# A hybrid attention and expert block: the token search in two halves, and neighbourhood units taken in pairs on VectorE

**Profile.** How to read it: one execution, slowest core, us unless ns; L and a number is a source line. 1 busy time by engine, 2 the same in 40 slices (tenths; PEclk the granted TensorE clock), 3 DMA queues, 4 the chain that set the end, 5 groups by cost and what they waited for, 6 DMA issues and landing times.

```text
span 1084.3 us, 12396 instructions
## 1 busy us (share of the span) xinstructions
PE 970.4 (89%) x4995; PEld 594.4 (55%) x4995; DVE 443.7 (41%) x757; ACT 312.3 (29%) x573; POOL 36.0 (3%) x30
## 2 busy tenths in 40 slices
PE   5899999987899999999999189999999989899885
PEld 4788776765677888888786033333333333333222
DVE  3621567676574233335431813232323232323224
ACT  4722556554564323233432100101101010000004
POOL 0180000000000000000000000000000000000000
PEclk9999999989999999999999689999999999989998
DMA  9423120212100452322387789999999999999993
GB/s 295 137 79 97 39 79 20 64 40 95 35 28 2 123 144 86 108 87 79 116 337 322 291 318 432 426 426 428 426 429 427 430 426 429 428 430 427 427 424 120
DMA packets 55896, 258.92 MB, mean 239 GB/s; under 512 B 4366, under 2 KB 33451, under 8 KB 43051
## 3 DMA queue, kind: packets, MB, share of 16 engines
q1 hardware_dynamic: 54410, 253.56, 59.2%
q0 software_dynamic: 1152, 4.19, 1.0%
q10 hardware_dynamic: 288, 0.53, 0.2%
HBM read 254.08 MB, written 4.19 MB: 238 GB/s over the span
## 4 chain that ended last, share of the span: by engine, by line
PE 68%; DMA 16%; DVE 8%; ACT 4%; issue 3%; SPq 1%; ACTq 0%; DVEq 0%; POOLq 0%
PE bank L1323 13%; DMA gu_w<-in_w_up 12%; PE bank L1044 10%; PE bank L1045 10%; PE bank L1046 10%; PE bank L1358 8%; DMA down_w<-in_w_down 2%; PE bank L1087 2%; PE bank L1121 2%; PE bank L1078 2%; PE bank L1302 2%; PE bank L1174 1%; PE bank L1175 1%; PE bank L1176 1%; DMA w_raw<-in_w_mem_kv 1%
## 5 line engine op out<-in xcount | busy, mean ns | idle before, releaser
L1323 PE MATMUL bank<-gu_w,xs_t 128*64 128x512 f32 x1024 | 236.1, 608 | 13.1 <-DMA gu_w<-in_w_gate 11.9
L1323 PEld LDWEIGHTS bank<-gu_w,xs_t 128*64 128x64 f32 x1024 | 71.4, 139 | 160.7 <-issue 138.4
L1420 DVE TENSOR_TENSOR w_lo<-w_raw,w_hi 128x2048 fp32r<-128x2048 f32 (+4 forms) x71 | 97.4, 1372 | 144.0 <-ACT w_hi L804 144.0
L1044 PE MATMUL bank<-nt_hi,w_hi 128*128 128x512 f32 x336 | 137.0, 408 | 3.6 <-DVE nt_lo L1580 1.9
L1046 PE MATMUL bank<-nt_hi,w_lo 128*128 128x512 f32 x336 | 132.3, 394 | 0.0
L1045 PE MATMUL bank<-nt_lo,w_hi 128*128 128x512 f32 x336 | 132.2, 394 | 0.0
L1358 PE MATMUL bank<-down_w,hidden_t 128*64 128x512 f32 x464 | 105.3, 604 | 7.8 <-ACT hidden_t L990 5.9
L1674 DVE TENSOR_TENSOR h_tok<-bank,h_tok 128x512 f32<-128x512 f32 x120 | 74.4, 683 | 25.7 <-PE bank L1302 25.7
L804 ACT ACTIVATE w_hi<-w_raw 128x2048 fp32r<-128x2048 f32 (+4 forms) x71 | 80.5, 1137 | 8.9 <-PE bank L1176 7.4
L1044 PEld LDWEIGHTS bank<-nt_hi,w_hi 128*128 128x128 f32 x336 | 63.8, 190 | 22.0 <-issue 8.6
L1046 PEld LDWEIGHTS bank<-nt_hi,w_lo 128*128 128x128 f32 x336 | 63.8, 190 | 13.6
(11 more groups left out here) (259 smaller groups left out, 1358.1 us busy)
## 6 DMA issues: line engine op xcount, KB each, us to landing
gu_w<-in_w_up SPq DMA_DIRECT2D x32, 2048.0 KB, 29.6
gu_w<-in_w_gate SPq DMA_DIRECT2D x31, 2048.0 KB, 28.8
down_w<-in_w_down SPq DMA_DIRECT2D x29, 2048.0 KB, 21.8
w_raw<-in_w_in SPq DMA_DIRECT2D x22, 1024.0 KB, 5.0
w_raw<-in_w_mem_kv SPq DMA_DIRECT2D x4, 1024.0 KB, 9.5
w_raw<-in_w_out SPq DMA_DIRECT2D x4, 1024.0 KB, 5.0
last_down<-in_w_down_last SPq DMA_DIRECT2D x4, 1024.0 KB, 22.5
x_tok<-in_x SPq DMA_DIRECT2D x4, 512.0 KB, 11.6
```

The lines of the kernel that those rows point to most:

```text
L1044: pe.matmul(ps, l_hi, r_hi, start=(k == 0), stop=False)
L1323: last = pe.matmul(bank[m][CAP * hf:CAP * hf + CAP, :], xs_t[:, 4 * c + k, rows], gu_w[i][2 * m + c][:, k, HALF * hf:HALF * hf + HALF], st ...
L1420: dve.tensor_tensor(w_lo[j % 2][:, part], w_raw[j % 2][:, part], w_hi[j % 2][:, part].bitcast(F32), ALU.subtract).then_inc(w_lo_ready, end ...
```

**Old kernel.**

- time, median of three runs: 1087.1 us (1085.57 to 1091.54)
- the profiled execution: its time, its span: 1086.08 us, 1084.3 us
- TensorE busy: 970.4 us, 89% of the span
- VectorE busy: 443.7 us, 41%
- ScalarE busy: 312.3 us, 29%
- granted TensorE clock, mean: 0.967
- HBM, over the span: 238 GB/s

**Computes.**

```python
def neighbourhood_attention(q, k, v, rpb):      # 8 heads of 64, 8 x 64 grid, window 8 x 16
    ...
        logits = logits + bias.transpose(0, 2, 1, 3)[None]
        p = jax.nn.softmax(logits.reshape(b, h, GRID_W, kr * kc), axis=-1)
    ...

def expert_choice_ffn(x, w_router, b_router, w_gate, w_up, w_down):
    cap = EC_FACTOR * s // N_EXPERTS            # 64
    logits = jnp.einsum('bsd,de->bse', x, w_router) + b_router
    aff = jax.nn.softmax(logits, axis=-1)
    g, idx = lax.top_k(aff.transpose(0, 2, 1), cap)
    xs = jax.vmap(lambda xb, ib: xb[ib])(x, idx)
    hg = jnp.einsum('becd,edf->becf', xs, w_gate)
    hu = jnp.einsum('becd,edf->becf', xs, w_up)
    y = jnp.einsum('becf,efd->becd', jax.nn.silu(hg) * hu, w_down)
    y = y * g[..., None]
    return zeros.at[idx].add(y)                 # back to the 512 tokens
```

**Patch.** The search: the affinities are laid out as 64 rows of 256 columns (rows 0 to 15 the first 256 tokens of each expert, rows 32 to 47 the other 256, the rows between them zero), the eight rounds run on 256 columns, and the two sorted lists of 64 are folded into the 64 greatest by comparing entry n of one with entry 63-n of the other. The neighbourhood units: on an even unit VectorE does bias addition and maximum of this unit and the next; on an odd unit it scales this unit and the one before. Before, each step had the maximum of its own unit and the scaling of the one before. The buffers, and what is added to the code:

```diff
--- before.py
+++ after.py
@@ -448,11 +448,17 @@
         hr_tok = at("hr_tok", [P, TB, D], 80 * K)
 
         logit_t = at("logit_t", [N_EXP, S], 196 * K)
-        aff_t = at("aff_t", [N_EXP, S], 198 * K)
+        aff_t = at("aff_t", [CAP, S // 2], 198 * K)
         R = 176 * K
-        aff = at("aff", [P, TB, N_EXP], R)
-        top_v = at("top_v", [N_EXP, P], R + 256)
-        top_i = at("top_i", [N_EXP, CAP], R + 768, U32)
+        aff = at("aff", [P, TB, 2 * N_EXP], R)
+        top_v = at("top_v", [N_EXP, P], R + 512)
+        B = 204 * K + 512
+        half_v = at("half_v", [CAP, CAP], B)
+        half_i = at("half_i", [CAP, CAP], B + 256, U32)
+        half_f = at("half_f", [CAP, CAP], B + 512)
+        other_v = at("other_v", [N_EXP, CAP], B + 768)
+        other_f = at("other_f", [N_EXP, CAP], B + 1024)
+        kept = at("kept", [N_EXP, CAP], B + 1280)
         top_f = at("top_f", [N_EXP, P], R + 1024)
         slot_gain = at("slot_gain", [P, N_EXP], R + 1536)
         slot_id = at("slot_id", [P, N_EXP], R + 1600)
@@ -981,7 +987,7 @@
             act.wait_ge(routed, KB)
             act.activation(logit_t[:], bank[3][0:N_EXP, :], ACT.Copy).then_inc(logit_ready, 1)
             act.wait_ge(soft_in, 1)
-            act.activation(aff[:], aff[:], ACT.Exp).then_inc(soft_exp, 1)
+            act.activation(aff[:, :, 0:N_EXP], aff[:, :, 0:N_EXP], ACT.Exp).then_inc(soft_exp, 1)
             def hidden_units(e):
 
                 act.wait_ge(gate_mm, e + 1)
@@ -1275,8 +1281,8 @@
                 last = pe.transpose(bank[1][:, N_EXP * t:N_EXP * t + N_EXP], logit_t[:, P * t:P * t + P], ident[0:N_EXP, 0:N_EXP])
             last.then_inc(logit_tok, 1)
             pe.wait_ge(aff_ready, 1)
-            for t in range(TB):
-                last = pe.transpose(bank[2][0:N_EXP, P * t:P * t + P], aff[:, t, :], ident[:])
+            for b in range(2):
+                last = pe.transpose(bank[2][0:CAP, P * b:P * b + P], aff[:, 2 * b:2 * b + 2, :].rearrange("p a e -> p (a e)"), ident[:])
             last.then_inc(aff_ps, 1)
             pe.wait_ge(top_ready, 2)
             pe.transpose(bank[3][:, 0:N_EXP], top_v[:], ident[0:N_EXP, 0:N_EXP])
@@ -1545,16 +1551,16 @@
                         probs_out(dve, u, 1)
                     u = unit_at(st)
                     if u is not None:
-                        if UNITS[u][0] != "mla":
+                        if UNITS[u][0] == "mem":
                             greatest(u)
                         elif UNITS[u][3] == 0:
                             greatest(u)
                             greatest(u + 1)
-                    if u is not None and UNITS[u][0] == "mla":
+                    if u is not None and UNITS[u][0] != "mem":
                         if UNITS[u][3] == 1:
                             normalise(u - 1)
                             normalise(u)
-                    elif unit_at(st, NORM_LAG) is not None and UNITS[unit_at(st, NORM_LAG)][0] != "mla":
+                    elif unit_at(st, NORM_LAG) is not None and UNITS[unit_at(st, NORM_LAG)][0] == "mem":
                         normalise(unit_at(st, NORM_LAG))
                     g = group_ending(st, OUT_LAG)
                     if g is not None:
@@ -1623,34 +1629,46 @@
 
             scale_h((0, 1))
 
+            link(dve.memset(aff[:], 0.0))
             dve.wait_ge(bias_in, 16)
             dve.wait_ge(logit_tok, 1)
+            real = aff[:, :, 0:N_EXP]
             for t in range(TB):
-                last = dve.scalar_tensor_tensor(aff[:, t, :], bank[1][:, N_EXP * t:N_EXP * t + N_EXP], stat[:, 20 + t:21 + t], route_b[:],
+                last = dve.scalar_tensor_tensor(aff[:, 2 * (t % 2) + t // 2, 0:N_EXP], bank[1][:, N_EXP * t:N_EXP * t + N_EXP], stat[:, 20 + t:21 + t], route_b[:],
                                                 ALU.mult, ALU.add)
             link(last)
-            link(dve.tensor_reduce(row_stat[:, 0, :], aff[:], AX.X, ALU.max))
-            dve.tensor_tensor(aff[:], aff[:], row_stat[:, 0, :].unsqueeze(2).broadcast_to([P, TB, N_EXP]), ALU.subtract).then_inc(soft_in, 1)
+            link(dve.tensor_reduce(row_stat[:, 0, :], real, AX.X, ALU.max))
+            dve.tensor_tensor(real, real, row_stat[:, 0, :].unsqueeze(2).broadcast_to([P, TB, N_EXP]), ALU.subtract).then_inc(soft_in, 1)
             scale_h((2,))
             dve.wait_ge(soft_exp, 1)
-            link(dve.tensor_reduce(row_stat[:, 1, :], aff[:], AX.X, ALU.add))
+            link(dve.tensor_reduce(row_stat[:, 1, :], real, AX.X, ALU.add))
             link(dve.reciprocal(row_stat[:, 2, :], row_stat[:, 1, :]))
-            dve.tensor_tensor(aff[:], aff[:], row_stat[:, 2, :].unsqueeze(2).broadcast_to([P, TB, N_EXP]), ALU.mult).then_inc(aff_ready, 1)
+            dve.tensor_tensor(real, real, row_stat[:, 2, :].unsqueeze(2).broadcast_to([P, TB, N_EXP]), ALU.mult).then_inc(aff_ready, 1)
             scale_h((3,))
             dve.wait_ge(tok_ready, 1)
             dve.wait_ge(aff_ps, 1)
 
             for r in range(CAP // 8):
-                v8, i8 = top_v[:, 8 * r:8 * r + 8], top_i[:, 8 * r:8 * r + 8]
-                left = bank[2][0:N_EXP, :] if r == 0 else aff_t[:]
+                v8, i8 = half_v[:, 8 * r:8 * r + 8], half_i[:, 8 * r:8 * r + 8]
+                left = bank[2][0:CAP, 0:S // 2] if r == 0 else aff_t[:]
                 link(dve.max(v8, left))
                 link(dve.max_index(i8, v8, left))
                 if r < CAP // 8 - 1:
                     link(dve.match_replace(aff_t[:], v8, left, -1.0))
-            for r in range(2):
-                last = dve.tensor_copy(top_f[:, CAP * r:CAP * r + CAP], top_i[:])
-            last.then_inc(top_ready, 1)
-            dve.tensor_copy(top_v[:, CAP:2 * CAP], top_v[:, 0:CAP]).then_inc(top_ready, 1)
+
+
+            def twice(t):
+                return t[0:N_EXP, :].unsqueeze(1).broadcast_to([N_EXP, 2, CAP])
+
+            pairs = "e (a n) -> e a n"
+            dve.tensor_copy(other_v[:], half_v[2 * N_EXP:3 * N_EXP, ::-1])
+            link(dve.tensor_copy(half_f[:], half_i[:]))
+            dve.tensor_tensor(kept[:], half_v[0:N_EXP, :], other_v[:], ALU.is_ge)
+            link(dve.tensor_scalar(other_f[:], half_f[2 * N_EXP:3 * N_EXP, ::-1], float(S // 2), None, ALU.add))
+            dve.tensor_tensor(top_v[:].rearrange(pairs, a=2), twice(half_v), twice(other_v), ALU.max).then_inc(top_ready, 1)
+            link(dve.tensor_tensor(half_f[0:N_EXP, :], half_f[0:N_EXP, :], other_f[:], ALU.subtract))
+            link(dve.tensor_tensor(half_f[0:N_EXP, :], half_f[0:N_EXP, :], kept[:], ALU.mult))
+            dve.tensor_tensor(top_f[:].rearrange(pairs, a=2), twice(half_f), twice(other_f), ALU.add).then_inc(top_ready, 1)
             dve.wait_ge(top_ps, 1)
             for i in range(2):
                 last = dve.tensor_copy(slot_tok[CAP * i:CAP * i + CAP, :], bank[3][CAP * i:CAP * i + CAP, N_EXP + i:2 * N_EXP:2])
```

**Outcome.** Change in run time: -1.1%.

The changed kernel takes 1075.55 us (median of 4, 1074.69 to 1077.8) against 1086.76 us beside it: ratio 0.9888, 95% interval 0.9864 to 0.9912, so 1.1% faster, and the interval does not reach 1. The profiled execution took 1075.25 us, its span is 1073.4 us, 10.9 us under that of before. The prediction was 1082.0 us with a range down to 1078.5; about half of the gain was not foreseen.

What follows compares the result with a forecast made beforehand. Bounds: VectorE in the search, the weight stream (427 GB/s) after it, TensorE in the neighbourhood units. Passes 6.0 us saved, fold 1.2 us lost, transposes 0.3 us saved: 5.1 us; pairing 0; forecast 1082.0 us, range 1078.5 to 1085.5.

Steps and rivals of the forecast that it cites:

- The search: Token search, where VectorE works alone and TensorE waits: halving the row makes the slots ready 5.1 us earlier.
- 23 passes over 256 columns instead of 512: VectorE's passes in the token search: 256 fewer columns save 0.26 us a pass, 6.0 us in all.
- the fold of the two halves: End of the token search: eight small instructions replace three, at 0.22 us each, costing 1.2 us more.
- two transposes instead of four: Transposes of the token search: two fewer give back some 0.3 us.
- it would reach the end: Expert stage: buffers come free 5.1 us earlier, the weight stream's hole shrinks as much, the bytes end as much sooner.
- The gather of the first rows: Start of the expert stage: the gather may meet transfers still under way, costing under 1 us.
- the term for taking the neighbourhood units in pairs: Neighbourhood units: odd units ready a step earlier, splits behind the second maximum; counted 0, within 2 us either way.
- the waits of TensorE for VectorE in that stage: Neighbourhood units: busy TensorE hardly waits, 1.2 us for scaled probabilities and 1.8 us for a weight's low part.

**Why the prediction was half right.**

The search was predicted at 5.1 us and gave 4.96: 6.0 us from 23 passes over 256 columns instead of 512 (a pass fell from 0.69 to 0.42 us; 6.05 measured), 1.2 us more for the fold of the two halves (1.44 measured), 0.3 us from two transposes instead of four (0.35). That it would reach the end, because the experts' weight stream had a hole just there, held too: from the start of the search to the end of the span the time fell from 482.1 to 477.4 us, and the stream moved 358 GB/s instead of 319 over the 48 us from the start of the search. The gather of the first rows, put at under 1 us of loss, took 0.26 us longer. That the sum came within 0.2 us is in part luck, as the fold was put 0.24 us too low and the other two terms together 0.1 us too low. With the search in halves alone the kernel took 1080.7 us against 1085.8 (ratio 0.996, 0.9937 to 0.9983).

The step that failed is the term for taking the neighbourhood units in pairs: "I count 0, within 2 us either way". That term was worth as much as the search. With the pairing alone the kernel took 1079.45 us against 1085.82 (ratio 0.9946, 0.993 to 0.9962), 5.9 us. The forecast took the waits of TensorE for VectorE in that stage as too small to gain from, and it counted only two of them, 1.8 us for a weight's low part and 1.2 us of a weight load for scaled probabilities. The same view of the kernel before, 107 to 212 us, has two more, of matmuls:

```profile
PE bank L1121 <- DVE y_na_lo L1439: 1.2, 2, 1.0
...
PE bank L1087 <- DVE probs L1491: 0.7, 1, 0.7
```

So the matmuls waited 3.7 us for VectorE, of which 0.8 us is left with the change. TensorE was indeed the busy engine: of the fifteen distances from the first scores of one pair of units to those of the next, thirteen did not move by more than 0.04 us with the pairing alone. But the waits were not spread thin: they sat in two places, and pairing removed the first and most of the second. The first is a wait of 1.77 us for the fourth quarter of a weight's low part; with it gone that distance is 5.0 us where it was 8.2 in one execution and 6.7 and 6.6 in two others. The second is ahead of the last pair, with 0.74 us for scaled probabilities and 0.96 us for an output's low part, of which 0.52 us is left; that distance is 5.65 us instead of 7.09.

The next two views show both sides of the first one, and at their ends the waits of the second. The timeline of the kernel before:

```profile
130.17 0.51 ACT L895 ACTIVATE probs<-probs,soft_m 128x256 f32<-128x256 f32 x1 [1.18 <-DVE soft_m L1477]
...
132.36 0.70 PE L1058 MATMUL bank<-k_na,q_na 64*128 64x256 f32 x4
132.39 0.42 DVE L1477 TENSOR_REDUCE soft_m<-probs 128x1 f32<-128x256 f32 x1
...
132.84 0.51 ACT L895 ACTIVATE probs<-probs,soft_m 128x256 f32<-128x256 f32 x1 [1.18 <-DVE soft_m L1477]
...
133.35 0.61 ACT L804 ACTIVATE w_hi<-w_raw 128x512 fp32r<-128x512 f32 x1
...
134.00 0.69 DVE L1420 TENSOR_TENSOR w_lo<-w_raw,w_hi 128x512 fp32r<-128x512 f32 x1 [0.73 <-ACT w_hi L804]
...
134.84 0.77 PE L1044 MATMUL bank<-nt_hi,w_hi 128*128 128x512 f32 x1 [1.77 <-DVE w_lo L1420]
...
135.40 0.63 PE L1045 MATMUL bank<-nt_lo,w_hi 128*128 128x512 f32 x1
...
191.70 0.55 PE L1087 MATMUL bank<-ident,probs 128*128 128x128 f32 x3 [0.74 <-DVE probs L1491]
...
193.21 0.66 PE L1121 MATMUL bank<-probs_t,v_na 128*64 128x128 f32 x8 [0.96 <-DVE y_na_lo L1439]
```

The timeline of the changed kernel:

```profile
132.13 0.51 ACT L901 ACTIVATE probs<-probs,soft_m 128x256 f32<-128x256 f32 x1
...
132.64 0.61 ACT L810 ACTIVATE w_hi<-w_raw 128x512 fp32r<-128x512 f32 x1
...
133.54 0.69 DVE L1426 TENSOR_TENSOR w_lo<-w_raw,w_hi 128x512 fp32r<-128x512 f32 x1
...
133.56 0.70 PE L1064 MATMUL bank<-k_na,q_na 64*128 64x256 f32 x4
...
134.37 0.47 PE L1050 MATMUL bank<-nt_hi,w_hi 128*128 128x512 f32 x1
...
189.65 0.66 PE L1127 MATMUL bank<-probs_t,v_na 128*64 128x128 f32 x8 [0.52 <-DVE y_na_lo L1445]
```

In the old order every unit was one chain through two engines: maximum, exponential, high part, low part, and only then the next bias addition. The exponentials of successive units began 2.7 us apart (130.17, 132.84, 135.51) while TensorE starts a pair every 5.06 us there, 2.5 us a unit, so VectorE fell behind until a product was missing. With pairing the maximum of the odd unit is taken before the low part of the quarter; the exponentials of one pair begin at 130.60 and 132.13, the high part follows without a wait for the low part before it, and the low part ends 0.7 us after the pair's scores start, not 2.3 us after. TensorE does not wait for it.

Two runs bound this reading. With only the third and fourth quarters of that weight's split moved one unit earlier, in the old order, the wait turned into one of 1.41 us for scaled probabilities two pairs later, and the stage took 90.2 us, close to the 90.5 us of the old order: the chain was behind, not one product. (That kernel took 1088.6 us against 1085.8; its profiled execution was the fastest of six and does not show why.) With only the maxima paired, the scalings still one by one, TensorE waited 3.4 us in ten places and its weight loads 9.4 us in thirteen, and the kernel took 1087.2 us: the scaling that TensorE wants next stood behind the second bias addition, which waits for TensorE. So the 3.4 us that pairing takes off the stage at full clock (90.5 us with only the search changed, 87.1 with pairing) need both halves of it.

The rest of what pairing gave, 5.9 less 3.4, is probably granted clock, which the forecast had no term for. A stall of TensorE in this kernel can be followed by work at 0.50, the lower of the two levels (1.2 against 2.4 GHz). In the profile before, the matmuls after the 1.77 us wait took 0.63 us each instead of 0.40, and that distance was 1.6 us longer than in the two other profiles of the old order with the same wait. The Trainium skill, page "TensorE: Matmul & The Clock Gate", section "What's actually happening", says that "the default state is throttled, and activity releases the throttle"; the rows agree in that the clock was 1.00 in the busy stretches and fell only in a wait of TensorE, at most 1.5 us after one, or behind its last matmul, in all eight profiles. In the unchanged stretch from memory to latent units the same work took 62.3 us of TensorE at a mean clock of 0.91 before and 59.8 us at 0.95 in the changed kernel; the stretch is 2.6 us shorter (76.0 and 73.4 us), and the kernel with pairing alone has the short form as well. With the 3.4 us above that makes 6.0 us, near the 5.9 us measured.

What speaks against calling this shown: the paired kernel with five matmuls added had the long form of that stretch again (75.7 us, 0.91) and still took 1078.0 us, against 1086.7 for the kernel before. The mean granted clock over all executions settles it no better. It was 0.968 for the kernel before (22) and 0.972 with pairing alone (10), but also 0.971 with the search alone (10) and 0.971 with the maxima alone paired (6), which gained nothing. So the 3.4 us of waits are shown, and the clock's share is only likely.

The main cause of the measured 1.1%: about 5 us from a search over half the columns, nearly all of it on the path, and about 6 us from pairing, which removed the first of two stalls of TensorE and most of the second (3.4 us) and with them, probably, part of the time at half clock.

**What to carry to other kernels.**

A small total of waits on the busy engine is not yet nothing to gain: look how many places it sits in, what the product that came last was waiting for in turn, and what the clock did after it. Where two engines hand work to and fro in program order, the length of one trip against the busy engine's step says whether they fall behind; reordering them pays only if what the busy engine wants next does not stand behind a wait for that same engine. Before a serial search, see if it can run on more rows and fewer columns; here a pass over 256 columns of 64 rows took 0.42 us where one over 512 columns of 16 rows took 0.69.

**What was not expected of the hardware.**

A wait of one length was not followed by one length of half clock. In the stretch from memory to latent units TensorE waits 4.3 us for the low part of the compressed query in every profile. Windows over that wait and over the half clock after it, of the kernel before and of the changed one:

```profile
234.40:238.70 4.30, 0.02 (x1) 0.02 (x1) 4.26 (x9) 1.89 (x5) 0.00 (x0) 0.83 0.33 75
237.20:244.00 6.80, 5.29 (x15) 4.25 (x16) 5.76 (x13) 0.00 (x0) 0.00 (x0) 0.50 0.40 150
```

```profile
230.80:235.10 4.30, 0.04 (x1) 0.00 (x0) 4.26 (x9) 1.91 (x5) 0.00 (x0) 0.95 0.28 88
234.70:238.10 3.40, 2.96 (x9) 2.50 (x10) 3.30 (x7) 0.00 (x0) 0.00 (x0) 0.50 0.59 243
```

The mean clock over the wait is 0.83 in the first, so it had fallen some 1.5 us before TensorE resumed, and stayed down for 6.8 us; in the second it is 0.95, the fall came some 0.5 us before, and the half clock lasted 3.4 us. The two runs with added matmuls, with 0.84 and 0.80 over the same wait, both had 6.8 us. All eight profiles fall into these two kinds: in five the clock fell 1.3 to 1.7 us before TensorE resumed and stayed down for 6.8 us; in three it fell 0.5 us before or just after, and stayed down for 3.4 us. Delaying the old order by 2.4 us did not bring the short form, and delaying the new one by 1.2 us brought the long one; what decides when in the wait the clock falls stays open. The Trainium skill, page "TensorE: Matmul & The Clock Gate", section "What's actually happening", says that the window by which activity is judged is free-running and does not reset when a kernel starts. This fits that the 22 executions of the kernel before had mean clocks of 0.961 to 0.973.
